# First and third attention: scores one tile ahead, taken ahead of the scaling, and constant products at the head of units

**Profiler page.** How to read it: one execution, slowest core, us unless ns; L and a number is a source line. 1 busy time by engine, 2 the same in 40 slices (tenths; PEclk the granted TensorE clock), 3 DMA queues, 4 the chain that set the end, 5 groups by cost and what they waited for, 6 DMA issues and landing times.

```text
span 3621.9 us, 41941 instructions
## 1 busy us (share of the span) xinstructions
PE 3478.8 (96%) x16940; PEld 2772.5 (77%) x16940; DVE 1728.9 (48%) x2073; ACT 797.4 (22%) x1170; POOL 1201.0 (33%) x534
## 2 busy tenths in 40 slices
PE   7999999989999999989999999999999999999997
PEld 5767877778888888777876678888888868767675
DVE  4323433352323223588866642322322368888835
ACT  4433100020000000332234430000000141333452
POOL 2222344323433433333321134334333424222222
PEclk9999999999999999999999999999999999999998
DMA  2111211111111111122111011111111101111111
GB/s 95 39 36 38 93 47 46 47 35 47 46 52 46 46 52 46 35 66 81 59 34 33 23 41 47 52 46 46 52 46 58 47 18 60 59 60 58 44 35 64
DMA packets 52163, 178.96 MB, mean 49 GB/s; under 512 B 5728, under 2 KB 6368, under 8 KB 52064
## 3 DMA queue, kind: packets, MB, share of 16 engines
q1 hardware_dynamic: 38016, 138.43, 11.7%
q10 hardware_dynamic: 14048, 39.10, 3.2%
HBM read 172.79 MB, written 4.72 MB: 49 GB/s over the span
## 4 chain that ended last, share of the span: by engine, by line
PE 85%; DVE 8%; ACT 3%; issue 3%; POOL 1%; DMA 0%; ACTq 0%; DVEq 0%; POOLq 0%
PE acc L389 69%; PE acc L407 4%; PE acc L744 2%; PE acc L720 2%; PE acc L709 2%; PE acc L426 2%; DVE conv_slots L1733 1%; PE acc L473 1%; DVE rstd L618 1%; DVE normed L650 1%; DVE x_lo L488 0%; DVE h L897 0%; POOL w_lo L2060 0%; DVE window_scores L777 0%; PE acc L1355 0%
## 5 line engine op out<-in xcount | busy, mean ns | idle before, releaser
L2046 POOL TENSOR_TENSOR w_hi<-raw,zero 128x1024 fp32r<-128x1024 f32 x264 | 515.6, 1953 | 2365.2 <-PE acc L389 1663.1
L389 PE MATMUL acc<-x_hi,w_hi 128*128 128x512 f32 x2512 | 778.4, 391 | 5.7 <-POOL w_lo L2060 3.0
L389 PE MATMUL acc<-x_lo,w_hi 128*128 128x512 f32 x2512 | 774.2, 389 | 0.0
L389 PE MATMUL acc<-x_hi,w_lo 128*128 128x512 f32 x2512 | 774.0, 389 | 0.0
L2060 POOL TENSOR_TENSOR w_lo<-raw,w_hi 128x1024 fp32r<-128x1024 f32 x262 | 678.9, 2591 | 20.5
L897 DVE TENSOR_TENSOR h<-h,acc 128x1024 f32<-128x1024 f32 x312 | 380.7, 1221 | 554.9 <-PE acc L389 554.9
L389 PEld LDWEIGHTS acc<-x_hi,w_hi 128*128 128x128 f32 x2512 | 470.0, 188 | 106.7 <-POOL w_lo L2060 4.7
L389 PEld LDWEIGHTS acc<-x_lo,w_hi 128*128 128x128 f32 x2512 | 471.9, 188 | 98.7
L389 PEld LDWEIGHTS acc<-x_hi,w_lo 128*128 128x128 f32 x2512 | 471.8, 188 | 98.5
L1164 DVE TENSOR_TENSOR hid<-act_g,acc 128x1024 f32<-128x1024 f32 x44 | 53.7, 1221 | 570.7 <-PE acc L389 554.7
L483 ACT ACTIVATE hid_hi<-hid 128x1024 fp32r<-128x1024 f32 x44 | 46.7, 1061 | 909.2 <-DVE hid L1164 909.2
(11 more groups left out here) (332 smaller groups left out, 4068.9 us busy)
## 6 DMA issues: line engine op xcount, KB each, us to landing
raw<-blocks SPq DMA_DIRECT2D x264, 512.0 KB, 3.4
near_bias<-bias ACTq DMA_DIRECT2D x16, 512.0 KB, 4.0
h<-x_t ACTq DMA_DIRECT2D x8, 512.0 KB, 8.2
h<-x_t ACTq DMA_DIRECT2D x1, 4096.0 KB, 15.5
q_past<-q_dram ACTq DMA_DIRECT2D x8, 512.0 KB, 5.6
w_own<-r_dram ACTq DMA_DIRECT2D x8, 512.0 KB, 6.5
out_t<-out_rows ACTq DMA_DIRECT2D x8, 512.0 KB, 3.0
band_bias<-bias ACTq DMA_DIRECT2D x4, 640.0 KB, 4.1
```

What stands on the lines that cost most here:

```text
L389: ins = pe.matmul(acc[s][:, c], w[:, slot, tile, :], part[:, c], start=(n == 0 and m == 0), stop=(n == last and m == 2))
L2046: pool.tensor_tensor(hi, whole, nothing, ALU.add).then_inc(hi_split, 1)
```

**Starting point.**

| what | value |
|---|---|
| median of 3 runs | 3624.6 us (3622.15 to 3625.77) |
| profiled execution, time and span | 3623.64 us, span 3621.9 us |
| granted TensorE clock, mean | 0.985 |
| TensorE busy | 3478.8 us, 96% |
| VectorE busy | 1728.9 us, 48% |
| ScalarE busy | 797.4 us, 22% |
| chain that ended last, by engine | TensorE 85%, VectorE 8%, ScalarE 3%, issue 3%, GpSimd 1% |

**Computes.**

```python
def chunked_rel_attention(q, k, v, rel_bias):       # first: 64-token chunks, 9 chunks of keys, 8 heads of 64
...
    scores = jnp.einsum('bcqhd,bckhd->bhcqk', qc, kb).astype(jnp.float32) * (Dh ** -0.5)
...
    scores = scores + bias[None, :, None, :, :]
...
    scores = jnp.where(valid[None, None, :, None, :], scores, jnp.float32(-1e30))
    probs = jax.nn.softmax(scores, axis=-1).astype(v.dtype)
    out = jnp.einsum('bhcqk,bckhd->bcqhd', probs, vb)

def neighbourhood_attention(q, k, v, rpb):          # third: 8 rows x 16 columns of keys, 8 heads of 64
...
        s = jnp.einsum("bhwd,bhiwjd->bhwij", q_row, k_win).astype(jnp.float32) * scale
...
        s = s + bias.transpose(0, 2, 1, 3).astype(jnp.float32)[None]
        p = jax.nn.softmax(s.reshape(B, N_HEADS, GRID_W, kh * KW), axis=-1)
...
        return jnp.einsum("bhwij,bhiwjd->bhwd", p, v_win)
```

**Patch.** TensorE makes score(n+1) ahead of the transposes of n-1 in the first and third attention too. VectorE takes the scores of tile p and then scales tile p-1, with one reciprocal for the two heads; the columns of `small` alternate between tiles, and the constant 3e38 is written once for a unit. The third attention gets a buffer for scores of its own, which lies over `near_hi` and `near_lo`; it took its scores in place of the probabilities before. Constant 128x128 products (`keep_clock`) are put ahead of the attention (12 in the first, 10 in the third), after score(0) (9 and 18) and after score(1) (3 and 12). The hardware loops over the units of the first attention are written out.

```diff
@@ buffers @@
-            v_tok=at("near_v_tok", 148.625, [P, TT, P]), v_t=at("near_v_t", 156.625, [P, TOK]), scores=None,
+            v_tok=at("near_v_tok", 148.625, [P, TT, P]), v_t=at("near_v_t", 156.625, [P, TOK]),
+            scores=at("near_scores", 176.625, [P, 2, 576]),
@@ att_tensor @@
-            for n in range(ahead):
-                score(n)
+            score(0)
+            keep_clock(pe, idle[0])
             for n in range(TT + 2):
-                if n + ahead < TT:
-                    score(n + ahead)
+                if n + 1 < TT:
+                    score(n + 1)
+                if n == 0:
+                    keep_clock(pe, idle[1])
@@ att_vector @@
                 slots = [await_acc(dve, t) for _ in range(2)]
-                ch.link(dve.memset(small[:, 60:61], 3e38))
-                ch.sync()
                 for side, s in enumerate(slots):
+                    if p:
+                        dve.wait_ge(exp_done, t.next("exp_done"))
                     dve.tensor_tensor_reduce(
-                        out=a.probs[:, p % 2, side, 0:count] if a.scores is None else a.scores[:, side, 0:count],
-                        in0=acc[s][:, 0:count], in1=table[:, side, :], scale=-1.0,
+                        out=a.scores[:, side, 0:count], in0=acc[s][:, 0:count], in1=table[:, side, :], scale=-1.0,
                         scalar=small[:, 60:61], op0=ALU.add, op1=ALU.min,
-                        accum_out=small[:, side:side + 1]).then_inc(acc_free[s], 1)
+                        accum_out=small[:, own + side:own + side + 1]).then_inc(acc_free[s], 1)
...
+                if p == TT - 1:
+                    for _ in range(2):
+                        dve.wait_ge(exp_done, t.next("exp_done"))
+                ch.link(dve.reciprocal(small[:, own + 4:own + 6], small[:, own + 2:own + 4]))
+                ch.sync()
                 for side in range(2):
-                    dve.wait_ge(exp_done, t.next("exp_done"))
-                    ch.link(dve.reciprocal(small[:, 4 + side:5 + side], small[:, 2 + side:3 + side]))
-                    ch.sync()
...
             for p in range(TT + 1):
+                if p < TT:
+                    take_scores(p)
                 if p >= 1:
                     norm_probs(p - 1)
-                if p < TT:
-                    take_scores(p)
@@ projections_tensor, att1_tensor, near_tensor @@
             feature_block(pe, t)
+            keep_clock(pe, 12)
             await_all_taken(pe, t)
...
-            with t.loop(2, acc0=20, acc1=20, block=6, p_ready=32, turned_copied=40, hi_ready=2, lo_ready=2):
-                for _ in range(2):
-                    projections_tensor(pe, t)
-                    att_tensor(pe, t, band, keys_1)
...
+            for _ in range(HEAD_PAIRS):
+                projections_tensor(pe, t)
+                att_tensor(pe, t, band, keys_1, idle=(9, 3))
...
+                keep_clock(pe, 10)
                 await_all_taken(pe, t)
-                att_tensor(pe, t, near, keys_3)
+                att_tensor(pe, t, near, keys_3, idle=(18, 12))
```

More of the change, by code:

```diff
@@ L678, in await_parts, with att_tensor @@
             pe.wait_ge(lo_ready, t.count("lo_ready"))
-        def att_tensor(pe, t, a, keys, next_block=True, joint=False):
-            ahead = 1 if joint else 0
+        def att_tensor(pe, t, a, keys, next_block=True, joint=False, idle=(0, 0)):
+            sink = 1 if joint else 0
             def rows_of(side):
@@ L720, in turn @@
                     return pe.transpose(turned[bank][0:w, at * P:(at + 1) * P],
-                                        a.probs[:, p % 2, side, ahead + c * P:ahead + c * P + w], ident[:, :])
+                                        a.probs[:, p % 2, side, sink + c * P:sink + c * P + w], ident[:, :])
                 for side in range(2):
@@ L786, in norm_probs @@
                 count, own = keys(p)[1], 8 * (p % 2)
+                for _ in range(2):
+                    dve.wait_ge(exp_done, t.next("exp_done"))
+                ch.link(dve.reciprocal(small[:, own + 4:own + 6], small[:, own + 2:own + 4]))
+                ch.sync()
                 for side in range(2):
-                    dve.wait_ge(exp_done, t.next("exp_done"))
-                    ch.link(dve.reciprocal(small[:, own + 4 + side:own + 5 + side],
-                                           small[:, own + 2 + side:own + 3 + side]))
-                    ch.sync()
                     probs = a.probs[:, p % 2, side, 1:1 + count]
@@ L804, in take_scores @@
                 _, count, bias_at = keys(p)
+                own = 8 * (p % 2)
                 if bias_of is None:
@@ L809, in take_scores @@
                 slots = [await_acc(dve, t) for _ in range(2)]
-                ch.link(dve.memset(small[:, 60:61], 3e38))
-                ch.sync()
-                for side, s in enumerate(slots):
-                    dve.tensor_tensor_reduce(
-                        out=a.probs[:, p % 2, side, 0:count] if a.scores is None else a.scores[:, side, 0:count],
-                        in0=acc[s][:, 0:count], in1=table[:, side, :], scale=-1.0,
-                        scalar=small[:, 60:61], op0=ALU.add, op1=ALU.min,
-                        accum_out=small[:, side:side + 1]).then_inc(acc_free[s], 1)
@@ L819, in norm_probs @@
-            def norm_probs(p):
-                count = keys(p)[1]
+                for side, s in enumerate(slots):
+                    if p:
+                        dve.wait_ge(exp_done, t.next("exp_done"))
+                    dve.tensor_tensor_reduce(
+                        out=a.scores[:, side, 0:count], in0=acc[s][:, 0:count], in1=table[:, side, :], scale=-1.0,
+                        scalar=small[:, 60:61], op0=ALU.add, op1=ALU.min,
+                        accum_out=small[:, own + side:own + side + 1]).then_inc(acc_free[s], 1)
@@ L821, in norm_probs @@
+            def norm_probs(p):
+                count, own = keys(p)[1], 8 * (p % 2)
+                if p == TT - 1:
+                    for _ in range(2):
+                        dve.wait_ge(exp_done, t.next("exp_done"))
+                ch.link(dve.reciprocal(small[:, own + 4:own + 6], small[:, own + 2:own + 4]))
+                ch.sync()
                 for side in range(2):
-                    dve.wait_ge(exp_done, t.next("exp_done"))
-                    ch.link(dve.reciprocal(small[:, 4 + side:5 + side], small[:, 2 + side:3 + side]))
@@ L824, in norm_probs @@
-                    ch.sync()
                     probs = a.probs[:, p % 2, side, 0:count]
-                    dve.tensor_scalar(probs, probs, small[:, 4 + side:5 + side], None, ALU.mult).then_inc(p_ready, 1)
+                    dve.tensor_scalar(probs, probs, small[:, own + 4 + side:own + 5 + side], None, ALU.mult)\
+                       .then_inc(p_ready, 1)
+            ch.link(dve.memset(small[:, 60:61], 3e38))
+            ch.sync()
             for p in range(TT + 1):
+                if p < TT:
+                    take_scores(p)
@@ L852, in exponential @@
                 act.wait_ge(acc_free[s], t.count(f"acc{s}"))
[L853 to L856, removed]
+                own = 8 * (p % 2)
+                act.activation(a.probs[:, p % 2, side, 0:count], a.scores[:, side, 0:count], ACT.Exp,
+                               scale=-1.0, bias=small[:, own + side:own + side + 1],
+                               accum_out=small[:, own + 2 + side:own + 3 + side]).then_inc(exp_done, 1)
             def copy_turned(p):
@@ L918, in att1_tensor @@
             feature_pair(pe, t, expect_parts(t, KT))
-            with t.loop(2, acc0=20, acc1=20, block=6, p_ready=32, turned_copied=40, hi_ready=2, lo_ready=2):
-                for _ in range(2):
-                    projections_tensor(pe, t)
-                    att_tensor(pe, t, band, keys_1)
-                    feature_block(pe, t)
-                    t.next("hi_ready")
-                    t.next("lo_ready")
+            for _ in range(HEAD_PAIRS):
+                projections_tensor(pe, t)
+                att_tensor(pe, t, band, keys_1, idle=(9, 3))
+                feature_block(pe, t)
+                t.next("hi_ready")
+                t.next("lo_ready")
@@ L927, in att1_scalar @@
         def att1_scalar(act, t, ch):
             ch.reset()
[L929 to L938, removed]
+            for n in range(HEAD_PAIRS):
+                act.dma_start(band.bias[:, :, :], bias_1[n]).then_inc(bias_in, 16)
+                qkv_scalar(act, t, band)
+                att_scalar(act, t, ch, band, keys_1)
+                split_hi(act, t, band.total[:, :], att_hi[:, n, :])
+                t.next("lo_ready")
@@ L940, in att1_vector @@
         def att1_vector(dve, t, ch):
             ch.reset()
[L942 to L950, removed]
+            for n in range(HEAD_PAIRS):
+                pass_acc(t, 4)
+                dve.wait_ge(bias_in, t.next("bias_in") * 16)
+                att_vector(dve, t, ch, band, keys_1)
```

(1 more changed line is left out.)

**After the run.** Run time went up by 0.97%.

The changed kernel took 3658.49 us (median of 4 runs, 3652.54 to 3661.86), the kernel before 3623.38 us (median of 4, 3619.80 to 3625.77). The ratio is 1.0097, with a 95% interval of 1.0082 to 1.0112: 35 us slower.

What follows compares the result with a forecast made beforehand. TensorE was taken to bound the kernel, held up in the two attentions only at unit starts. Four units each gave 8 + 8 = 16 us, less 1 us for products: 15 us won, 3609 us, range 3597 to 3620 us.

Steps and rivals of the forecast that it cites:

- The order: First and third attention: taking the next scores before the scaling wins about 2 us in each of eight units, 16 us.
- the later tiles: First attention, last 15.4 us of the stretch: nearly TensorE-bound, with under 1 us to give.
- The work of VectorE that was to start earlier: Third attention: taps and row additions hold TensorE 11.8 us in all; scores and scaling ending earlier start them earlier.
- The constant products: Both attentions: 256 added products at 0.118 us, 30 us in all; most fill remaining waits, 1 us lost.
- The gain of the clock: First 10.5 us of first-attention stretch: mean clock 0.68; 8.7 us busy would be about 5.9 us at full clock.
- The way to a slower kernel that I named: Waits already shortened by new order, half the products on the path: +15 us, 4 us won, 3636 us; slower chance 0.07.

**Why the prediction was wrong.**

I forecast 3609 us, 15 us faster; the kernel took 3658 us, 35 us slower. Two steps failed, the first in its sign and the second in its size.

**The order.** The step: "I expect about 2 us won" in each of eight units from taking the scores ahead of the scaling, 16 us in all. Measured, with the constant products taken out of the change, the kernel still took 3644 us, 21 us above before. This is the main cause of the outcome, and it is waiting: in the eight stretches of the attentions (each from the first scores of a unit to the first dense product behind them) TensorE stood idle for 40.8 us in place of 20.2 us, at nearly the same busy time (204.0 and 201.2 us), and the waits of scores for VectorE to free a slot rose from 15.7 to 31.3 us. The prediction named the reason itself, that only two slots exist and one tile holds both, and then drew the wrong conclusion from it. The scores of tile n+1 may start only when VectorE has taken tile n. In the old order the transposes of tile n-1 ran on TensorE in that time; in the new order they stand behind the waiting scores, and what runs in their place is the work of a tile earlier, which at the head of a unit is nothing or a smaller tile. In a unit of the first attention, at the same granted clock of 1.00, TensorE waited 2.9 us for slots in the new order and 0.8 us in the old one with the same constant products, and the stretch took 27.83 against 25.38 us. That there was little to win was also in the page: in the later tiles of a unit TensorE was busy for 14.67 of 15.4 us. The work of VectorE that was to start earlier, the additions of output rows in the third block, still held TensorE for 10.9 us, where it had been 11.8 us.

That the slots are the reason is borne out by putting both heads of a tile of up to 512 keys into one slot, so that two such tiles can be in flight: in the first attention the waits before scores fell from 12.2 to 5.9 us with the constant products in, and from 15.6 to 7.6 us without them. Without products, and with the later taking of outputs named below in both, the kernel fell from 3640 to 3615 us. But most of that gain is not the waits: in the eight stretches TensorE's idle time fell by 2.4 us and its busy time by 24.0 us, as the granted clock rose, from 0.88 to 1.00 in the second unit. Even so, scores in this kernel waited longer for slots (24.3 us) than in the kernel before (15.7 us), so no run shows the look-ahead itself to be worth anything.

**The constant products.** The step: 256 products at 0.118 us, 30 us, of which 1 us is lost. The price was wrong by a factor of two: I divided the busy time by the count of records, and one fp32 product leaves two records. The list of groups went from 812 to 1324 records, 63 us of work. And more than 1 us lay on the path: alone, in the old order, they cost 15 us (3638 against 3623 us). In the first attention it is the 12 products ahead of the scores, which take 2.8 us where the wait for the keys was 1.2 us; the ones behind the first scores cost nothing there (25.4 us for the stretch, which took 25.1 to 25.9 us in the four units before). In the third the second scores start 5.3 us after the first, where before they started after 3.0 us. The rest was paid back by filled waits and by the clock, which was 0.87 in the second unit of the first attention and is 1.00.

**What held.** The gain of the clock came as foreseen, and the later tiles had nothing to give. The way to a slower kernel that I named, half of 30 us of products on the path, gave 3636 us; that it met the run with the products alone, 3638 us, was luck, by a price that was half the true one. It left out the order's own loss. I did not see a third cost either: ScalarE takes the outputs of the first half before the copies of its step, and in the new order the value products that it waits for come one score later. It stood still for 2.3 us in a unit. With that instruction moved behind two copies the kernel took 3652 us, 6 us less, and 4 us less with the products out; the eight stretches in the traces fell by 7.7 and 3.2 us.

What stays open: which of the parts of the new order (TensorE's, VectorE's, or in the third attention the single buffer for scores in place of two) carries how much of the loss was not tried apart. Of the 17 us that the order costs in the stretches at a clock of 1.00, the slots gave back 5 us and the later taking of outputs 8 us, each tried alone. And the old order with two small tiles in flight, which might be as fast as the new one or faster, was not run.

**What to carry to other kernels.**

Work put ahead in an engine's order can help only if the buffer that it writes is free by then; count the slots and ask what stands behind the new wait, since all of it waits too. Here the look-ahead without a second place lost 21 us. With two small tiles in flight and one ScalarE instruction moved it was 6 us faster than the kernel before, and that by a higher granted clock, not by shorter waits: split a gain into busy and idle time before naming its cause. Price a filler instruction by the time that one call takes in the timeline, not by busy time over records, and compare that with the wait that it is to fill: in the third attention 18 calls took 4.2 us where the wait had been 1.8 us.

**What the runs showed of the hardware.**

One constant product of 128x128 in fp32 leaves two records and takes 2.27 / 9 = 0.25 us at a granted clock of 1.00. The Trainium skill, "FP8 and Floating Point Precision", section "TensorE Precision Notes", says that true FP32 takes four passes through the array; 4 x 128 columns at 2.4 GHz, with one column a cycle assumed, would be 0.21 us, an estimate from that page, and the trace agrees to within a fifth.

Waits of about a microsecond can cost more than their length. In the second unit of the first attention three waits of 0.8 to 1.2 us before scores went along with a mean granted clock of 0.88, a mixture of the 1.2 and the 2.4 GHz level, and with 2.7 us more busy time for the same work than in the run that put a small tile into one slot and so shortened them, at 1.00 (both without added products). The Trainium skill, "TensorE: Matmul & The Clock Gate", Part 1, has it that the throttled state is the default and that activity releases it; these two runs agree with that. The idle time of a stretch alone does not tell its clock: the second unit of the kernel before had 2.5 us of it at 0.87, the run with small tiles in one slot 3.3 us at 1.00. Nor does every such wait lower it: in the change without products, scores of the third attention waited 1.8 us twice in a row in the first unit at 1.00 and in the second at 0.85. In the first attention two small tiles in flight gave the same clock of 1.00 as the filler products did, without the filler's 15 us.
